# Compression stage with split float32r products and page loads of 64 partitions

### What is the reference?

```python
def compress(rows, w1, w2, pe):
    B, L = rows.shape[:2]
    nc = (L - CMP_BLOCK) // CMP_STRIDE + 1
    idx = jnp.arange(nc)[:, None] * CMP_STRIDE + jnp.arange(CMP_BLOCK)[None, :]
    blk = rows[:, idx] + pe[:, None, :]
    blk = blk.transpose(0, 1, 3, 2, 4).reshape(B, nc, NSA_KV_HEADS, CMP_BLOCK * HEAD_DIM)
    return jax.nn.gelu(blk @ w1) @ w2
...
nsa_all = jnp.concatenate([gather_pages(c_nsa, page_table), nsa_s], axis=1)
kc = compress(rows[:, :, 0], w_ck1, w_ck2, pe_ck)
vc = compress(rows[:, :, 1], w_cv1, w_cv2, pe_cv)
```

### What was edited?

The first layer is computed from split operands. The weights and the turned rows are rounded to float32r by ScalarE ("hi"), VectorE forms the rest ("lo"), and three float32r matmuls (hi by hi, hi by lo, lo by hi) replace one float32 matmul. A sample is worked in two halves of 128 columns of each head, with the last block column of the first half carried over. A page goes into 64 partitions by two DMAs, one for even and one for odd rows, in pieces of 64 elements, so that a transpose gives both rows' elements on 128 partitions and one instruction rounds a whole tile. SyncE and GpSimd load four pages of each quarter; ScalarE loads none. The position bias is no longer a chain of its own but two further columns of the prompt's product. The raw weights lie in the buffer that later takes the window state, so that state's loads wait for the split weights. The order of the first loads changes with it.

```diff
-        PAIRS, QUARTER = 16, 8 * 256
+        QUARTER, HALF, FIRST, BIAS = 8 * 256, 8, 127, 65
...
-        w1 = sb("w_cmp1", [P, 2, 2, 8, P])
+        w1 = mix_flat[:, 0:4096].rearrange("p (k a j n) -> p k a j n", k=2, a=2, j=8)
+        w1_hi = sb("w_cmp1_hi", [P, 2, 2, 8, P], F32R)
+        w1_lo = sb("w_cmp1_lo", [P, 2, 2, 8, P], F32R)
...
-        pg = g["late"][:, 0:4 * QUARTER].rearrange("p (s t e) -> p s t e", s=4, t=8)
-        xt = sb("rows_turned", [P, 2, 4, 8, 256])
+        pg = g["late"][:, 0:4 * QUARTER].rearrange("p (s t v r d) -> p s t v r d", s=4, t=4, v=4, r=2)
+        xt_hi = sb("rows_turned_hi", [P, 2, 4, 8, 129], F32R)
+        xt_lo = sb("rows_turned_lo", [P, 2, 4, 8, 129], F32R)
...
+        OWN = {"sync": (0, 2, 4, 6), "pool": (1, 3, 5, 7), "act": ()}
+        rows_loaded = {who: [sem(f"rows_loaded_{who}{s}") for s in range(4)] for who in OWN}
...
-        rows8 = io["cache_nsa_kv"][0].rearrange("n (s r) f j d -> (n s) r (f j d)", r=8)
-        def load_pages(eng, a):
+        def load_quarter(eng, who, b, h):
+            for i in OWN[who]:
+                page = eng.value_load(pt[0:1, bass.ds(b * NPAGE + 8 * h + i, 1)], min_val=0, max_val=NPOOL - 1)
+                half = 64 * (i % 2)
+                for r in range(2):
+                    rows = io["cache_nsa"][bass.ds(page * 64, 64), r, 0:256].rearrange("s (v d) -> s v d", v=4)
+                    eng.dma_start(pg[half:half + 64, h, i // 2, :, r, :], rows).then_inc(rows_loaded[who][h], 16)
+        def load_pages(eng, who):
             def quarter(b, h):
                 if not isinstance(b, int):
                     eng.wait_ge(turned, b * 16 + 4 * h - 8)
                 elif h == 3:
                     eng.wait_ge(turned, 4)
-                for i in range(a, 8, 2):
-                    page = eng.value_load(pt[0:1, bass.ds(b * NPAGE + 8 * h + i, 1)], min_val=0, max_val=NPOOL - 1)
-                    rows = rows8[bass.ds(page * 16, 16), :, 0:256]
-                    eng.dma_start(pg[16 * i:16 * i + 16, h], rows).then_inc((rows_loaded, others_loaded)[a][h], 16)
+                load_quarter(eng, who, b, h)
...
+        unit = lambda b, hf: 0 if b is None else b * 2 + 1 + hf
+        slot = lambda b, hf: 0 if b is None else 1 - hf
+        width = lambda b, hf: BIAS + 1 if b is None else FIRST + 1
+        def units(eng, first, phase, last):
+            first()
+            phase(None, 0, (0, 0))
+            phase(0, 0, (0, 1))
+            phase(0, 1, (1, 0))
+            with eng.Fori(1, NB - 2) as b:
+                phase(b, 0, (b, 1))
+                phase(b, 1, (b + 1, 0))
+            phase(NB - 2, 0, (NB - 2, 1))
+            phase(NB - 2, 1, (NB - 1, 0))
+            phase(NB - 1, 0, (NB - 1, 1))
+            phase(NB - 1, 1, None)
+            last(NB - 1)
+        TURN_AT = (0, 3, 7, 10, 14, 17, 21, 24)
...
+                    eng.dma_start(pe[:, kk, :], io[f"pe_cmp_{s}"][0].rearrange("(m r) d -> m (r d)", r=2)).then_inc(pe_loaded, 16)
+                for k in range(4):
+                    for r in range(2):
+                        rows = io["nsa_p"][2 * P * k:2 * P * (k + 1), 0:256].rearrange("(p r) (v d) -> r p v d", r=2, v=4)[r]
+                        eng.dma_start(pg[:, 3, k, :, r, :], rows).then_inc(prompt_loaded, 16)
                 eng.dma_start(pt[:, :], io["page_table"].rearrange("b (o n) -> o (b n)", o=1)).then_inc(table_ready, 16)
-                eng.dma_start(pg[:, 3], io["nsa_p"].rearrange("(p t) e -> p t e", t=8)[:, :, 0:256]).then_inc(prompt_loaded, 16)
+                for kk, s in enumerate("kv"):
+                    eng.dma_start(w1[:, kk], io[f"w_cmp1_{s}"][0].rearrange("(a j p) n -> p a j n", a=2, p=P)).then_inc(w_loaded[kk], 16)
+                for kk, s in enumerate("kv"):
+                    eng.dma_start(w2[:, kk], io[f"w_cmp2_{s}"][0]).then_inc(w2_loaded, 16)
...
-                eng.wait_ge(pe_saved, 1)
-                for kk in range(2):
-                    for m in range(16):
-                        mm = eng.matmul(ph[:, 0, kk:kk + 1], w1[:, kk, m // 8, m % 8, :], peT[:, kk, m:m + 1], start=(m == 0), stop=(m == 15))
-                mm.then_inc(hidden_done, 1)
-                eng.wait_ge(bias_saved, 1)
...
+                def turn_tile(b, hf, t):
+                    h, j = (3, t) if b is None else (2 * hf + t // 4, t % 4)
                     if b is None:
-                        if q == 0:
-                            eng.wait_ge(prompt_loaded, 16)
+                        if t == 0:
+                            eng.wait_ge(prompt_loaded, 128)
                     else:
                         if j == 0:
-                            eng.wait_ge(rows_loaded[h], b * 64 + 64)
-                            eng.wait_ge(others_loaded[h], b * 64 + 64)
-                        eng.wait_ge(saved[q % 2], b * 8 + 1 + q // 2)
+                            eng.wait_ge(rows_loaded["sync"][h], b * 128 + 128)
+                            eng.wait_ge(rows_loaded["pool"][h], b * 128 + 128)
+                        eng.wait_ge(rest_saved, b * 16 + 8 * hf + t + 1)
                     for v in range(4):
-                        src = pg[:, h, 2 * j + v % 2, (v // 2) * P:(v // 2 + 1) * P]
-                        mm = eng.transpose(px[:, q % 4, v * P:(v + 1) * P], src, ident[:, :])
+                        src = pg[:, h, j, v, :, :].rearrange("p r d -> p (r d)")
+                        mm = eng.transpose(px[:, t % 4, v * P:(v + 1) * P], src, ident[:, :])
                     mm.then_inc(turned, 1)
...
-                def phase(b, u, nb, nu, before):
-                    blocks = blocks_of(b)
+                def phase(b, hf, after):
+                    n, u = width(b, hf), slot(b, hf)
+                    if b is None:
+                        eng.wait_ge(pe_rest, 1)
+                        eng.wait_ge(rest_saved, 4)
+                    else:
+                        eng.wait_ge(rest_saved, b * 16 + 8 * hf + 12)
                     for kk in range(2):
-                        for e in range(2):
-                            eng.wait_ge(saved[e], 2 if b is None else b * 8 + 10)
                         if b is not None:
-                            eng.wait_ge(gelu_done, b * 2 + kk + 1)
-                        out = ph[:, kk, 0:2 * blocks].rearrange("p (v c) -> p v c", v=2)
+                            eng.wait_ge(gelu_done, b * 4 + 2 * hf + kk + 1)
+                        out = ph[:, kk, 0:2 * n].rearrange("p (v c) -> p v c", v=2)
                         for m in range(16):
                             half, j = m // 8, m % 8
-                            src = xt[:, u, 2 * kk:2 * kk + 2, j, half:half + blocks]
-                            mm = eng.matmul(out, w1[:, kk, half, j, :], src, start=(m == 0), stop=(m == 15))
+                            if b is None and j == 0:
+                                eng.wait_ge(w_rest, 2 * kk + half + 1)
+                            hi = xt_hi[:, u, 2 * kk:2 * kk + 2, j, half:half + n]
+                            lo = xt_lo[:, u, 2 * kk:2 * kk + 2, j, half:half + n]
+                            eng.matmul(out, w1_hi[:, kk, half, j, :], hi, start=(m == 0), stop=False)
+                            eng.matmul(out, w1_hi[:, kk, half, j, :], lo, start=False, stop=False)
+                            mm = eng.matmul(out, w1_lo[:, kk, half, j, :], hi, start=False, stop=(m == 15))
                             if m == 15:
                                 mm.then_inc(hidden_done, 1)
-                            if m % 2 == 1 and nb is not None:
-                                turn_pair(nb, 8 * kk + m // 2)
-                            if (kk, m) == (0, 3) and before is not False:
-                                values_product(before)
-                            if (kk, m) == (1, 7):
+                            step = 16 * kk + m
+                            if after is not None and step in TURN_AT:
+                                turn_tile(*after, TURN_AT.index(step))
+                            if step == 4 and b is not None and hf == 0:
+                                values_product(None if isinstance(b, int) and b == 0 else b - 1)
+                            if step == 23 and (b is None or hf == 1):
                                 keys_product(b)
...
-            def save_pair(eng, b, u, q):
-                eng.wait_ge(turned, (q if b is None else b * 16 + 4 + q) + 1)
-                if q < 2 and b is not None:
-                    eng.wait_ge(hidden_done, b * 2 + 1)
-                h, j = (0, q) if b is None else (q // 4, q % 4)
-                for r in range(2):
-                    for e in range(2):
-                        out = xt[64 * r:64 * r + 64, u, e:4:2, j:8:4, h * 64:h * 64 + 64]
-                        src = px[64 * e:64 * e + 64, q % 4, :].rearrange("p (k r c s) -> p k r s c", k=2, r=2, s=2)[:, :, r]
-                        ins = eng.tensor_copy(out, src) if q % 2 == 0 else eng.activation(out, src, ACT.Copy)
```

(163 more changed lines are left out.)

12 lines of the change are left out of this document (1 added, 11 removed).

### What did one profiled run look like?

The page is one execution under the profiler, slowest core; times in us unless marked ns, Lnnn a source line. Parts: engine busy times, 40 slices in busy tenths (PEclk is TensorE's granted clock), DMA queues, the critical chain, the costliest instruction groups (busy, mean ns, idle before and its releaser), DMA issues. The chain is left out here.

```text
span 2615.8 us, 42372 instructions
## 1 busy us (share of the span) xinstructions
PE 2303.3 (88%) x12990; PEld 1758.7 (67%) x12990; DVE 1229.1 (47%) x1968; ACT 811.3 (31%) x1464; POOL 619.7 (24%) x643
## 2 busy tenths in 40 slices
PE   8899993799997728888899999697999999999998
PEld 2444441655553426667677777576999999999998
DVE  1778784333333215667655666664111111135553
ACT  2122211333330004555545555422111111123332
POOL 0998984222201511221222121000000000000000
PEclk9999996799998868989978898898999999999999
DMA  7688877988861486544554363222211111122110
GB/s 249 201 260 267 265 250 224 141 119 110 109 117 31 89 207 170 145 121 121 157 130 122 102 167 104 90 81 68 74 46 47 48 44 48 44 73 73 62 45 25
DMA packets 266555, 316.94 MB, mean 121 GB/s; under 512 B 59450, under 2 KB 174564, under 8 KB 266044
## 3 DMA queue, kind: packets, MB, share of 16 engines
q1 hardware_dynamic: 205724, 244.10, 33.8%
q0 software_dynamic: 16288, 43.31, 9.5%
q10 hardware_dynamic: 44368, 27.40, 3.6%
HBM read 283.00 MB, written 36.44 MB: 122 GB/s over the span
## 5 line engine op out<-in xcount | busy, mean ns | idle before, releaser
L234 POOL TENSOR_TENSOR key_products<-key_pages,sb_q_rows 128x512 f32<-128x512 f32 x256 | 341.5, 1376 | 83.4 <-DMA key_pages<-in_cache_sb_kv 59.9
L382 PE MATMUL pp<-w_in_sb,xT_sb 128*128 128x512 f32 (+3 forms) x864 | 355.1, 571 | 6.4 <-DMA w_in_sb<-in_w_in 6.4
L2010 PE MATMUL pg<-h_turned_hi,w_gu_hi 128*128 128x344 f32 x1056 | 338.3, 320 | 9.8 <-DVE h_turned_lo L2058 9.8
L2012 PE MATMUL pg<-h_turned_hi,w_gu_lo 128*128 128x344 f32 x1056 | 338.2, 320 | 0.0
L2011 PE MATMUL pg<-h_turned_lo,w_gu_hi 128*128 128x344 f32 x1056 | 338.0, 320 | 0.0
L382 PEld LDWEIGHTS pp<-w_in_sb,xT_sb 128*128 128x128 f32 (+1 forms) x864 | 156.5, 183 | 195.8 <-issue 188.5
L659 PE MATMUL ph_c<-rows_turned,w_cmp 128*128 128x510 f32 (+1 forms) x576 | 252.0, 564 | 15.5 <-ACT rows_turned L683 12.1
L2053 DVE TENSOR_TENSOR w_gu_lo<-late,w_gu_hi 128x512 fp32r<-128x512 f32 x88 | 60.9, 692 | 402.1 <-ACT w_gu_hi L2023 402.1
L942 POOL TENSOR_SCALAR late<-late 128x128 f32<-128x128 f32 (+3 forms) x64 | 105.3, 1646 | 559.1 <-DVE late L1204 559.1
L2121 POOL DMA_DIRECT2D out_y_prompt<-y_rows x32 | 17.5, 546 | 904.9 <-DVE y_rows L2179 904.9
L2139 PE MATMUL py<-w_down_hi,act_hi 128*128 128x256 f32 x704 | 202.6, 288 | 16.6 <-DVE w_down_lo L2196 16.6
(11 more groups left out here) (286 smaller groups left out, 4195.6 us busy)
## 6 DMA issues: line engine op xcount, KB each, us to landing
key_pages<-in_cache_sb_kv SPq DMA_DIRECT2D x256, 256.0 KB, 3.1
late<-in_cache_sb_kv SPq DMA_DIRECT2D x256, 256.0 KB, 3.0
late<-in_w_gate_up SPq DMA_DIRECT2D x88, 256.0 KB, 2.9
late<-in_cache_nsa_kv SPq DMA_DIRECT2D x128, 128.0 KB, 6.1
late<-in_cache_nsa_kv POOLq DMA_DIRECT2D x128, 128.0 KB, 5.5
late<-in_w_down SPq DMA_DIRECT2D x4, 2816.0 KB, 10.6
w_in_sb<-in_w_in SPq DMA_DIRECT2D x5, 2048.0 KB, 17.6
scratch_T_hi<-turned_hi ACTq DMA_DIRECT2D x8, 896.0 KB
```

The costliest lines, as they stand in the source:

```text
L234: eng.tensor_tensor(prod[:, m % PR], kr[:, m % KR], qb[:, b % 2], ALU.mult).then_inc(multiplied, 1)
L382: mm = eng.matmul(pp[0:R, m % 4, 0:b - a], xT[:, u, k, 0:R], w[:, k, a:b], start=(k == 0), stop=(k == KT - 1))
L2010: eng.matmul(pg[:, e, c, 0:CW], w_hi[:, h, j, :], hT_hi[:, k, cols], start=k == 0, stop=False)
L2012: mm = eng.matmul(pg[:, e, c, 0:CW], w_lo[:, h, j, :], hT_hi[:, k, cols], start=False, stop=k == KT - 1)
```

### How long did it take before?

| Quantity | Before |
|---|---|
| median of three runs | 2613.86 us (2590.12 to 2622.38) |
| profiled execution, span | 2615.8 us |
| TensorE busy | 2303.3 us (88%) |
| VectorE busy | 1229.1 us (47%) |
| ScalarE busy | 811.3 us (31%) |
| GpSimd busy | 619.7 us (24%) |
| mean granted TensorE clock | 0.925 of full |

### What did the forecast say?

The prediction took TensorE to bound the compression, its cost being the sum of its matmuls: 201 + 12 - 14 - 15 - 7 = +177 us, all on the path, giving 2,795 us, 8 times in 10 between 2,735 and 2,870.

### What happened to the run time?

Faster: a run takes 1.3% less time than it did.

The changed kernel takes 2578.38 us (four runs, 2573.17 to 2587.69) against 2613.97 us before (four runs, 2590.12 to 2622.38): a ratio of 0.9867 with a 95% interval of 0.9818 to 0.9915, about 36 us faster. The profiled execution spans 2574.8 us against 2615.8 us.

What follows compares the result with a forecast made beforehand.

Steps and rivals of the forecast that it cites:

- the prompt's dearer products: Prompt part of the compression: 96 short float32r products, estimated at 0.24 us each, cost about 12 us more than before.
- The products, forecast to cost 201 us more: Samples' first layer: 192 float32r matmuls a sample at 0.288 us, 442 us for eight samples against 241.4 us before.
- The float32 row: Profile row before: a sample's 32 float32 matmuls over 510 columns show as 64 instructions; eight samples take 241.4 us.
- The strongest way to the other side: Products' weight loads hide, about 150 ns a matmul, products 230 us, kernel near 2,575 us; within 2% got 0.06.
- The loads were judged to stay hidden: Page loads in 256-byte pieces: under 40 us of each sample's 67 us, so off the path.
- The bias chain's 13.8 us: Position-bias matmuls of the compression: their removal counted as a gain of 13.8 us, all on the path.
- Of the waits, 15 us: TensorE's waits before products (13.8 us) and transposes (11.9 us): say 15 us of these 25.7 us removed.
- the 7 us at the end: A removal of about 7 us at the end, counted as a gain.

### Why was the prediction wrong?

The main cause of the gain is the start of the stage, which the prediction did not count. Pages that go into 64 partitions instead of 16 land sooner (3.0 us after their issue instead of 6.1 us on SyncE's queue), and with the bias chain out of the way as well, the first sample's product begins 53 us after the projection instead of 70 us. With just these two put into the old kernel it took 2596.2 us against 2611.9 us; the wider loads were not run without the shorter chain, so the two are known only together. The changed kernel with only its products put back to float32 took 2593.6 us against 2614.1 us. So 16 to 20 us come from here, and both of these traces show the stage 22.8 and 22.7 us shorter than the old kernel's.

The rest is the split products: about 15 us by the times (2578.4 against 2593.6 us, with intervals that overlap), but only 4.6 us by the stage in the traces (345.6 against 350.2 us). They make the eight samples 17.0 us shorter, and the prompt's dearer products take 12.4 us back. In the changed kernel's own trace the start is therefore only 4.7 us shorter than in the old kernel, and the eight samples are 22.6 us shorter. The two profiled executions differ by 41.0 us, of which only 27.3 us lie in this stage. How much of the 36 us is the products' therefore stays open; the two readings give 5 and 15 us.

- The products, forecast to cost 201 us more, were the step that failed. It took an instruction's length in the profile, 0.288 us, as the distance to the next one and read the 0.189 us of its weight load as hardly hidden. A float32r matmul over 256 columns starts 0.119 us after the one before it, which is less than the 0.189 us of a weight load, so the loads do overlap the matmuls. A fourth one in each step, 512 more in the samples, lengthened the eight samples by 61.2 us, 0.1195 us each. A sample's 192 then take 23 us, where its 64 float32 instructions over 510 columns, 0.43 us apart (four of them from 702.33 to 704.05 us in the timeline), took 27.5 us. Priced by spacing, the products come to 183 us against 220 us, a gain of 37 us and not a loss of 201 us; where ScalarE issued one page in four, so that the loads hid nothing, float32 products made the samples 34.8 us longer (288.9 against 254.1 us).
- The trace of the kernel before could have shown it: its three SwiGLU groups are busy 338 us each, 1,015 us together, and the last projection's three add 607 us, all of it within the last 826 us of the span. In the timeline, matmuls of 0.32 us start 0.16 us apart. Groups of one engine that together exceed the time that passed must overlap, and then none of their means is a price. The float32 row was read nearly rightly, 241.4 us where the spacing gives 220 us: its instructions follow one another within one group, and the group's busy time counts an overlap once.
- The Trainium skill, "TensorE: Matmul & The Clock Gate", section "Back-to-back issue gap", gives 262 cycles at 2.4 GHz for 256 columns, an estimate of 0.109 us from it. It calls this the gap of an isolated matmul and says that in a stream weight loads and matmuls are pipelined, with a shorter spacing at 512 columns and a longer one at 128. The trace's 0.119 us is within a tenth of the estimate.
- The strongest way to the other side was named: weight loads hidden, 0.150 us a matmul, 2,575 us. Its mechanism for the products is what happened, but it was given a small chance. That its time lies 3 us off is partly luck: a matmul took 0.119 us and not 0.150 us, and its sum held terms that were not gained, while the gain at the start was not in it.
- The loads were judged to stay hidden. In one sense this held: the DMA engines carried the 256-byte pieces at about half the share of before (47% against 87%). But two things were left out. The old loads were themselves a limit at the start, and the change doubles the number of loads: SyncE needs 1.16 us for each, 37 us for a sample's 32, while TensorE needs 32 us. With one of its four pages issued by ScalarE the eight samples fell from 280.5 to 254.1 us and the kernel from 2578.4 to 2559.4 us.
- The bias chain's 13.8 us, counted as a gain, were not on the path by themselves. Cut alone to the first of its 16 pieces, which leaves out the rest of the bias, it brought the old kernel nothing (2618.9 us against 2610.7 us): TensorE then waited 19.5 us for pages instead of 11.7 us. Of the waits, 15 us were counted as a gain, and they were not gained: before the samples' products they vanished (13.8 us before), but those for pages grew from 11.7 to 27.2 us and the prompt's product waited 7.0 us.
- The prompt's dearer products came out as forecast: 12 us more, and 10.9 and 12.4 us more to the first sample in the two pairs of runs that differ only in the products. This is partly luck. The forecast took 0.24 us for each of the 96; they started 0.21 us apart, with the granted clock at half for all of them. At the 0.119 us that 256 columns take at full clock they would need some 11 us and not 20 us (an estimate). With float32 products the clock was back at full nearly all the time from 480 us on. For the 7 us at the end no run shows a gain: SyncE's wait for the window state, the nearest row, was 7.4 us before and 7.9 us after.

### What carries over to other kernels?

Take the price of a matmul from the spacing of starts in the timeline, or from instructions per busy stretch, never from a group's mean; add up the groups of the engine and compare with the clock on the wall first. When a change multiplies loads, count what the issuing queue needs for one and set it beside the compute of the same step. Removing a chain at the start of a stage paid here only once the transfers that the stage needs next also arrived sooner.

### What did the runs show of the hardware?

- Spacing follows the granted clock. In the prompt's part of the kernel after, the granted clock was 0.50 from 460 to 480 us, that is 1.2 GHz, after TensorE had been busy for 3.77 of the 30.3 us before. From 480 to 500 us it was 0.58 in the mean. Matmuls of 132 columns there start 0.21 us apart (494.19 to 494.40 us), and the first ones of 256 columns as well (495.15 to 495.36 us). At 1.00 (2.4 GHz) the matmuls of 256 columns start 0.119 us apart. At the lower clock, 132 columns are no cheaper than 256.
- At 111 to 113 GB/s, pages into 16 partitions kept the DMA engines some 87% busy (43.9 + 43.3), into 64 partitions in the same 1 KB pieces 38% (19.2 + 18.6), and into 64 partitions in 256-byte pieces, at 116 GB/s, 47% (25.2 + 21.9). In these three kernels the target's partitions weigh more than the length of the pieces. The Trainium skill, "SBUF — State Buffer", section "Door 1: The DMA port swizzle", says that a range of 16 partitions reaches 4 of 16 ports and one of 64 reaches 8; the direction agrees with these shares.
- The same DMA of a load costs SyncE 0.599 us and GpSimd 0.615 us to issue for 64 KB in 256 pieces, and 0.56 and 0.53 us for 128 KB in 128 pieces: neither half the bytes nor twice the pieces moves it much, so between these two forms the number of loads is what the issuing engine pays for.
